# A two-layer decoder step: the order of weight split and residual scaling on ScalarE, and the order of slices in the last down projection

### What is the reference?

```python
D_MODEL, SEQ, DEC_BATCH, DEC_SEQ, D_FF = 1024, 512, 8, 4, 4096

def rms_norm(x, g):
    xf = x.astype(jnp.float32)
    xf = xf * lax.rsqrt(jnp.mean(xf * xf, axis=-1, keepdims=True) + EPS)
    return (xf * g.astype(jnp.float32)).astype(x.dtype)

def modulate(h, shift, scale):
    return h * (1.0 + scale[:, None, :]) + shift[:, None, :]

def trunk(x, c, paged, ...):
    for layer in range(DEPTH):            # 2 layers: attention + conv, then gated MLP
        sh1, sc1, g1, sh2, sc2, g2 = ada_terms(c, w_ada[layer], b_ada[layer])
        h = modulate(rms_norm(x, norm_g[layer, 0]), sh1, sc1)
        ...
        x = x + g1[:, None, :] * mix
        h = modulate(rms_norm(x, norm_g[layer, 1]), sh2, sc2)
        x = x + g2[:, None, :] * (jnp.square(jax.nn.relu(h @ w_ff1[layer])) @ w_ff2[layer])
    return rms_norm(x, g_final), ...
```

### What does the change do?

In the first up projections of both layers ScalarE copied the weights three units ahead, took relu and square of unit s, and scaled residual chunk s. Now it copies the weights, scales chunk s - 1, and then takes relu and square of unit s; chunk 7 is scaled in the first unit of the down projection. In the last down projection of layer 1, the first two units (256 tokens each) ran one after the other, eight slices each. Now the first runs slices 0 to 5, the second slices 0 to 5, the first 6 and 7, the second 6 and 7. The first chunk's transposes move from the middle of the second unit to the start of the third.

```diff
-            def early_relu(q, s, j, m, n):
+            def early_relu(q, s, j, m, n, between=None):
                 t = 4 * q + s
                 split_hi(ahead(q, s))
+                if between:
+                    between()
                 act.wait_ge(up_t, 3 * n + 3)
...
-                    early_relu(q0 + s // 4, s % 4, 32 * layer + s, s, 8 * layer + s)
-                    scaled_chunk(1 + 2 * layer, s)
+                    early_relu(q0 + s // 4, s % 4, 32 * layer + s, s, 8 * layer + s,
+                               (lambda: scaled_chunk(1 + 2 * layer, s - 1)) if s else None)
...
+                        if b == 0 and s == 0:
+                            scaled_chunk(1 + 2 * layer, KC - 1)
...
-            def part_unit(t, ps, wait_k, turn):
+            def part_products(t, ps, k):
                 cols = slice(0, 256) if ps == 0 else slice(256, NTOK)
+                for w, part in ((w_hi, 0), (w_hi, 1), (w_lo, 0)):
+                    ins = mm(last_rows(t % 2, ps), w[:, t % 4, k, :], hid[:, k, part, cols],
+                             start=(k == 0 and w is w_hi and part == 0), stop=(k == KC - 1 and w is w_lo))
+                if k == KC - 1:
+                    ins.then_inc(unit_done, 1)
+
+            def part_pair(t, wait_k):
+                for ks in (range(KC - 2), range(KC - 2, KC)):
+                    for u in (t, t + 1):
+                        if ks[0] == 0:
+                            pe.wait_ge(lo_done, u + 1)
+                            pe.wait_ge(psum_free, u + 1)
+                        for k in ks:
+                            if u == t:
+                                wait_k(k)
+                            part_products(u, 0, k)
+
+            def part_unit(t, ps, turns):
                 pe.wait_ge(lo_done, t + 1)
                 pe.wait_ge(psum_free, t + 1)
                 for k in range(KC):
-                    if wait_k:
-                        wait_k(k)
-                    if k == 5 and turn is not None:
-                        token_turn(turn, T_FF1 + 56)
-                    for w, part in ((w_hi, 0), (w_hi, 1), (w_lo, 0)):
-                        ins = mm(...)
-                ins.then_inc(unit_done, 1)
+                    if k in turns:
+                        token_turn(turns[k], T_FF1 + 56)
+                    part_products(t, ps, k)
...
-                for n in range(2 * KC):
-                    part_unit(T0 + 56 + n, n // KC,
-                              hid_k(3) if n == 0 else None, n - 1 if n else None)
+                part_pair(T0 + 56, hid_k(3))
+                for n in range(2, 2 * KC):
+                    part_unit(T0 + 56 + n, n // KC, {2: 0, 5: 1} if n == 2 else {5: n - 1})
                 token_turn(2 * KC - 1, T0 + 56)
```

More of the change, by code:

```diff
@@ L2363, in part_unit @@
                 for k in range(KC):
-                    if wait_k:
-                        wait_k(k)
-                    if k == 5 and turn is not None:
-                        token_turn(turn, T_FF1 + 56)
-                    for w, part in ((w_hi, 0), (w_hi, 1), (w_lo, 0)):
-                        ins = mm(last_rows(t % 2, ps), w[:, t % 4, k, :], hid[:, k, part, cols],
-                                 start=(k == 0 and w is w_hi and part == 0), stop=(k == KC - 1 and w is w_lo))
-                ins.then_inc(unit_done, 1)
+                    if k in turns:
+                        token_turn(turns[k], T_FF1 + 56)
+                    part_products(t, ps, k)
             def fast_up(layer, b):
```

### What did one profiled run look like?

How to read it: one execution, slowest core, us unless ns; L and a number is a source line. 1 busy time by engine, 2 the same in 40 slices (tenths; PEclk the granted TensorE clock), 3 DMA queues, 4 the chain that set the end, 5 groups by cost and what they waited for, 6 DMA issues and landing times.

```text
span 1329.0 us, 25734 instructions
## 1 busy us (share of the span) xinstructions
PE 1297.9 (98%) x10334; PEld 1210.3 (91%) x10334; DVE 763.4 (57%) x1411; ACT 560.9 (42%) x976; POOL 187.8 (14%) x270
## 2 busy tenths in 40 slices
PE   8999999999999999999999999999989999999997
PEld 6789877778888999899899999999989999999997
DVE  3534331666655875465456744667568764745765
ACT  3533331555344455145146322224444561642764
POOL 4300063971411000000000300003000000000000
PEclk9999999999999999999999999999999999999998
DMA  9977787215564425635525322223213231231342
GB/s 335 381 264 246 233 287 257 96 64 184 199 222 159 159 64 189 197 122 189 192 64 173 98 64 68 65 96 96 64 64 111 64 128 64 96 128 48 111 163 96
DMA packets 128835, 196.00 MB, mean 147 GB/s; under 512 B 5884, under 2 KB 104713, under 8 KB 125652
## 3 DMA queue, kind: packets, MB, share of 16 engines
q1 hardware_dynamic: 112004, 122.83, 28.4%
q0 software_dynamic: 16720, 71.64, 15.0%
HBM read 189.82 MB, written 4.62 MB: 146 GB/s over the span
## 4 chain that ended last, share of the span: by engine, by line
PE 89%; DVE 4%; ACT 3%; issue 2%; DMA 2%; POOL 0%; DVEq 0%; SPq 0%; ACTq 0%; POOLq 0%
PE gemm L1940 53%; PE gemm L2404 19%; PE gemm L2369 4%; PE aux_ps L1975 2%; PE gemm L2096 2%; PE aux_ps L2144 1%; PE stat_ps L2108 1%; DMA raw_panels<-in_w_in_ab 1%; ACT w_hi L683 1%; PE stat_ps L2044 1%; PE stat_ps L2286 1%; ACT P L1007 1%; PE aux_ps L2025 1%; DMA ada_w<-in_w_ada 1%; DVE w_lo L1189 1%
## 5 line engine op out<-in xcount | busy, mean ns | idle before, releaser
L1940 PE MATMUL gemm<-hid_split,w_hi 128*128 128x272 f32 x2048 | 344.4, 290 | 4.6 <-DVE hid_split L1326 4.0
L1940 PE MATMUL gemm<-h_split,w_hi 128*128 128x272 f32 (+1 forms) x1792 | 312.2, 296 | 3.2 <-DVE w_lo L1189 1.8
L1940 PEld LDWEIGHTS gemm<-hid_split,w_hi 128*128 128x128 f32 x2048 | 291.3, 190 | 18.5 <-issue 11.7
L1940 PEld LDWEIGHTS gemm<-h_split,w_hi 128*128 128x128 f32 x1792 | 254.5, 189 | 29.0 <-issue 22.7
L1189 DVE TENSOR_TENSOR w_lo<-raw_panels,w_hi 128x1024 fp32r<-128x1024 f32 x144 | 175.2, 1221 | 118.4 <-ACT w_hi L683 118.2
L683 ACT ACTIVATE w_hi<-raw_panels 128x1024 fp32r<-128x1024 f32 x144 | 150.4, 1053 | 190.6 <-PE gemm L1940 182.2
L1940 PE MATMUL gemm<-hid_split,w_lo 128*128 128x272 f32 x1024 | 212.8, 290 | 0.0
L1940 PE MATMUL gemm<-h_split,w_lo 128*128 128x272 f32 (+1 forms) x896 | 186.3, 289 | 0.0
L1940 PEld LDWEIGHTS gemm<-hid_split,w_lo 128*128 128x128 f32 x1024 | 161.4, 189 | 0.0
L2404 PE MATMUL gemm<-act_t,w_hi 128*128 128x272 f32 x768 | 146.3, 287 | 0.0
L1940 PEld LDWEIGHTS gemm<-h_split,w_lo 128*128 128x128 f32 x896 | 141.7, 188 | 0.0
(11 more groups left out here) (353 smaller groups left out, 1819.1 us busy)
## 6 DMA issues: line engine op xcount, KB each, us to landing
raw_panels<-in_w_ff SPq DMA_DIRECT2D x68, 1024.0 KB, 5.3
ada_w<-in_w_ada POOLq DMA_DIRECT2D x36, 1024.0 KB, 5.8
kv_ring<-in_cache_k SPq DMA_DIRECT2D x64, 256.0 KB, 3.4
raw_panels<-in_w_in_ab SPq DMA_DIRECT2D x12, 1024.0 KB, 10.8
kv_ring<-in_cache_v POOLq DMA_DIRECT2D x36, 256.0 KB, 4.3
raw_panels<-in_w_in_c SPq DMA_DIRECT2D x8, 1024.0 KB, 5.4
v_third<-in_cache_v POOLq DMA_DIRECT2D x28, 256.0 KB, 4.7
ada_first<-in_w_ada POOLq DMA_DIRECT2D x8, 512.0 KB, 11.7
```

Source lines behind the costliest of these rows:

```text
L1940: ins = mm(G[slot][:, 512 - T0W * (1 - half):512 + (T0W + rows) * half], w[:, s, k, :], rhs(k, part, T0W * half, T0W + rows * half), start ...
```

### How fast was the old version?

| | before |
|---|---|
| median of the timed executions | 1329.02 us |
| the profiled execution's own time | 1331.19 us |
| its span | 1329.0 us |
| TensorE matmul busy | 1297.9 us (98%) |
| VectorE busy | 763.4 us (57%) |
| ScalarE busy | 560.9 us (42%) |
| mean granted TensorE clock | 0.994 |
| share of TensorE in the chain that ended last | 89% |
| layer 1, first up projections: starts of the last two `t_up` writes on VectorE | 985.00 and 992.02 us |
| layer 1, first up projections: matmuls of one unit | 6.13 us |
| layer 1, first down unit: first matmul, idle before it | 985.96 us, 0.59 us |

### What was predicted before the run?

TensorE, busy for 98% of the span, was taken to set the end. Up projections 4.0 + 0.6 + 2.6 = 7.2 us, last down projection net about 0, at best 1.3, gave 1321.7 us, range 1320.1 to 1323.2.

### What happened to the run time?

Run time went down by 0.56%.

The kernel after took a median of 1323.02 us (1320.82 to 1327.29) over eight executions, the kernel before 1331.09 us over the eight beside it. The ratio is 0.9944 with a 95% interval from 0.9932 to 0.9956: about 7.5 us faster, between 5.9 and 9.1.

A forecast was written before the change was run, and what follows sets the result against it.

The forecast's parts named there:

- this mechanism: Layer 1, first up projections: with the weight copy first, 1.83 us of VectorE idle go, 7.02 us a step becoming 5.2.
- the price of TensorE's waits in the up projections: Layer 1, first up projections and the down projection behind them: 4.0 + 0.6 + 2.6 = 7.2 us gained.
- the wait on the last hidden slice: Layer 1, first down projection: TensorE's wait of 4.01 us for the last hidden slice vanishes, 4.0 us gained.
- the one ahead of the down projection: Layer 1, before the first down projection: TensorE's wait of 0.59 us vanishes too, 0.6 us gained.
- The clock's term: Layer 1, behind the 4.01 us wait: 24 matmuls take 3.0 us instead of 5.6 at clock 0.50, 2.6 us gained.
- Layer 0 gave nothing: Layer 0, up projections: no gain, since units also carry adaLN products and the chain of waits shows no gap there.
- net about 0: Layer 1, last down projection: 1.96 us wait filled, new wait of about 2.5 us; net about 0, at best 1.3 us.
- the lower clock behind the new wait: Last down projection, third unit: starts near 1271.9 instead of 1273.2, with 1.5 us to lose to the lower clock.
- 1.5 us of lower clock behind the old wait: Last down projection: the half clock behind the filled wait of 1.96 us goes, 1.5 us.

### Why was the prediction right in its mechanism, and where its terms were off?

**The main cause.** The kernel is faster because, in layer 1's first up projections, ScalarE now copies the next weights before it scales the residual chunk. Before, the copy stood behind the scaling, the scaling behind VectorE's chunk, and VectorE's weight subtraction behind the copy: a loop of 7.02 us a step beside 6.13 us of matmuls, with VectorE idle 1.83 us in each step. With the copy first that idle time is gone, VectorE waits 0.96 us for TensorE instead, and TensorE's waits in this stretch (0.54, 0.59 and 4.01 us) are all gone. From the norm statistics to the first fast block (the up projection of the second block of hidden channels) TensorE took 103.98 us before and 95.47 after. With this part of the change alone it took 95.46, and the whole kernel 0.9941 (0.9922 to 0.9959) of the time before, as with the complete change, 0.9944 (0.9932 to 0.9956). The prediction had this mechanism: it said that the last hidden slice would be ready about 3.5 us after the down projection's start and be wanted after 5.3, and it was ready after 3.62 and wanted after 5.28.

**The step that failed: the price of TensorE's waits in the up projections.** The prediction gave this part 7.2 us: 4.0 us for the wait on the last hidden slice, 0.6 us for the one ahead of the down projection, and 2.6 us for the lower clock behind them. It gave 8.51 us in the profiled pair. The clock's term was right: when TensorE was kept working through the old wait with thirty added transposes, the hidden slice came no earlier, yet the granted clock stayed at 1.00 (2.4 GHz), 25 matmuls took 3.2 us instead of 5.6 at 0.50 (1.2 GHz), and the stretch fell from 103.98 to 101.33 us, by 2.65. The other 5.86 us, from 101.33 to 95.47, are the waits, which the sum put at 4.6. It left out a third wait, for a PSUM bank, at the start of the last up unit (kernel before):

```profile
978.99 0.75 PE L1940 MATMUL gemm<-h_split,w_hi 128*128 128x272 f32 x4 [0.54 <-DVEq L1321]
```

And it took each wait at the idle time that the rows show. Counted from matmul start to matmul start, less the 0.13 us at which matmuls follow one another, the waits of 0.54, 0.59 and 4.01 us cost 0.69, 0.74 and 4.18 us, 5.61 together. For the last 0.25 us no run shows a cause of its own.

**The lower clock is a real term, but not a fixed one.** With only the last down projection changed, the same 4.0 us wait was followed by a mean clock of 0.70 over 5.6 us, where the kernel before had 0.50, and the stretch took 1.1 us less.

**Layer 0 gave nothing, as forecast.** The stretch took 56.90 us before and 56.89 after. Its up units carry adaLN products besides: one takes TensorE 7.35 us there, more than the 7.02 us that the loop takes in layer 1.

**The last down projection: net about 0 was forecast, 0.5 us were lost.** The prediction said that the wait of 1.96 us for the hidden slices would be exchanged for about 2.5 us for the third unit's PSUM bank; that the third unit would start 1.3 us earlier all the same; and that the lower clock behind the new wait would take 1.5 us of that. The wait came, 2.41 us. That VectorE's order makes it is shown: with the residual put ahead of the weight subtraction for two units, the third unit followed the first two at once and the stretch took 54.69 us instead of 56.47. Counted from the end of the last fast block, the third unit started after 8.16 us (1265.92 - 1257.76) instead of 9.45 (1273.08 - 1263.63), 1.3 us earlier. Its start in the kernel before:

```profile
1273.08 0.40 PE L2369 MATMUL gemm<-hid_split,w_hi 128*128 128x256 f32 x2
```

The lower clock took 1.5 us: from the third unit's start to the end of the second chunk's transposes it was 3.98 us, at a mean clock of 0.55 over most of it, and 2.45 us with the last down projection changed alone, where the clock stayed at 1.00. What the prediction put at nothing is that the first chunk's two transposes (0.22 us at full clock) move into the third unit with the change. The residual that frees the bank comes 7.53 us after the last fast block in both kernels, so filling TensorE's wait ahead of it can win only the 9 matmuls, 1.06 us, that no longer lie behind it. Where the clock stayed up, that was seen: 54.96 us against 55.95, 1.0 less. With the fall of the clock it became 56.47, 0.5 more. So this part of the change is worth between +1.0 and -0.5 us by the clock behind its wait, and the times of the kernel with it alone cannot show it (0.9985, 0.9965 to 1.0005).

The prediction also said that 1.5 us of lower clock behind the old wait would go. Its sum did not rest on that, and nothing comes back there: with the old slice order and the up projections changed, the clock did not fall behind that wait, and the stretch still took 55.87 us against 55.95, because the transposes in the second unit then waited 1.26 us for the same residual.

**The absolute time was near in part by luck.** The gain of the up projections was put 1.3 us too low and that of the last down projection 0.5 us too high; the two errors work against each other, and 7.3 us stand against 8.0 in the stretches of the profiled pair; the timed runs, 7.5 us with 5.9 to 9.1, cannot tell the two apart. The forecast of 1321.7 us took its 7.3 us from 1329.02, the median of three executions. Eight executions had a median of 1331.09, and 28 further ones 1332.43 (1328.86 to 1341.44), so the start was 2 us or more too low. The measured 1323.02 us came out at the upper end of the range of 1320.1 to 1323.2.

What stays open: when the clock falls behind the waits of 1.96 and 2.41 us. The first was seen with a fall in two profiles and without one in a third, the second once each way.

### What carries over to other kernels?

When one engine splits weights ahead for another and also serves a chain that the other feeds, put the work whose inputs are long there (the copy) before the work that waits for the other engine (the scaling); look for a loop whose period is above that of the bounding engine, since its excess builds up and is paid late (here in two short waits and one of 4.01 us at the end of eight steps). Before filling a wait, find what the engine will wait for next and when that comes counted from a fixed event: if it comes no earlier, only the work moved ahead of it is won. Compare stretches of two traces from their own starts, since 2 to 3 us from ahead of the changed stretches lay between these profiles.

### What did the runs show of the hardware that was not expected?

GpSimd's small multiply of the chunk's sample tokens (128x32, reads and writes SBUF) took about 1157 ns in all eight steps in the three kernels with the new order of the up projections, and about 244 ns in the three with the old one. By tile, kernel before and then kernel after (durations min/median/max in ns, first and last start):

```profile
L512 POOL TENSOR_TENSOR h_all<-uu,amod x8: 243/244/246, 947.0 to 996.1; 128x32 f32<-128x32 f32 x8
```

```profile
L512 POOL TENSOR_TENSOR h_all<-uu,amod x8: 1157/1158/1161, 949.6 to 991.4; 128x32 f32<-128x32 f32 x8
```

In the new order it starts just after VectorE's weight subtraction has begun (949.62 and 949.46 us, the subtraction lasting 1.22 us); in the old one it started in VectorE's idle time, at 946.97 us. The Trainium skill, "SBUF — State Buffer", section "Who interferes with whom", says that a VectorE instruction with two SBUF inputs contends with a GpSimd instruction that reads SBUF; the trace agrees, with 1157 ns against 244. Nothing waited for the result here, so it cost no time.

TensorE's clock did not follow from the length of a wait alone: behind the 1.96 us wait it fell to 0.50 in the kernel before, averaged 0.53 over 3.6 us in the kernel with the added transposes, and stayed at 1.00 with the up projections changed alone; behind the 2.41 us wait it averaged 0.55 in the kernel after and stayed at 1.00 with the last down projection changed alone.
